# A closing layer norm moved from a stage of its own into the experts' stage

### What does this kernel compute?

```python
def reference(x, ...):
    for l in range(DEPTH):                                     # DEPTH = 1
        mix = token_mixer(x, w_in[l], b_in[l], ...)
        x = layer_norm(DEEPNORM_ALPHA * x + mix, ln1_g[l], ln1_b[l])
        ffn = moe_ffn(x, router_w[l], router_bias[l],          # 64 experts, top 8, hidden 256, and a shared one
                      exp_w_gate[l], exp_w_up[l], exp_w_down[l], sh_w_gate[l], sh_w_up[l], sh_w_down[l])
        x = layer_norm(DEEPNORM_ALPHA * x + ffn, ln2_g[l], ln2_b[l])
    return x

def layer_norm(x, g, b):
    mu = jnp.mean(x, axis=-1, keepdims=True)
    var = jnp.mean(jnp.square(x - mu), axis=-1, keepdims=True)
    return (x - mu) * lax.rsqrt(var + LN_EPS) * g + b
```

### What was edited?

The stage of the closing norm is gone. Its programs now follow the last item in the experts' block, and its semaphores belong to that stage. The loads of `acc` wait on SyncE for the two scatter semaphores. The rows are loaded into `merged`; ScalarE's throw-away output goes to `x_main[0]`, a gather buffer. Both VectorE passes work in place, and the first of them waits for `squared` (ScalarE has read the piece a second time) where it waited for `centred` (ScalarE has made the negative mean).

```diff
-def experts(nc, m, cst, io, scr, it, ln2):
+def experts(nc, m, cst, io, scr, it, ln2, merged, out):
...
+        norm = OutputNorm(a, merged, x_main[0], scr, ln2, out)
...
             def _(sp):
...
                 for name, row in (("gain", io["ln2_g"]), ("shift", io["ln2_b"])):
                     sp.dma_start(ln2[name][:, :], row.broadcast_to((P, D))).then_inc(ln2["loaded"], 16)
+                for j in range(2):
+                    sp.wait_ge(scattered[j], 32 * (loops + 1))
+                norm.load(sp)
+                norm.store(sp)
...
             def _(act):
...
                 turn(2 * loops + 1, 1, False, False, loops)
+                norm.statistics(act)
...
             def _(dve):
...
                 turn(2 * loops + 1, 1, False, False, loops)
+                norm.apply(dve)
...
-def output_norm(nc, m, scr, ln2, out):
-    with ExitStack() as stack:
-        a = Memory(nc, stack)
-        rows = a.sb("ln2_rows", [P, NT, D])
-        result = a.sb("ln2_out", [P, NT, D])
-        junk = a.sb("ln2_junk", [P, D])
...
-                for s in range(NT):
-                    if s:
-                        dve.wait_ge(centred, s)
-                    ch(dve.scalar_tensor_tensor(out=result[:, s, :], in0=rows[:, s, :], scalar=part(s, NEG_MEAN),
-                                                in1=ln2["gain"][:, :], op0=ALU.add, op1=ALU.mult))
...
+class OutputNorm:
+    def __init__(self, m, merged, junk, scr, ln2, out):
+        self.rows, self.junk, self.ln2 = merged, junk, ln2
...
+    def load(self, sp):
+        for s in range(NT):
+            sp.dma_start(self.rows[:, s, :], self.acc_d[:, s, :]).then_inc(self.ld[s], 16)
+
+    def store(self, sp):
+        for s in range(NT):
+            sp.wait_ge(self.ready, s + 1)
+            sp.dma_start(self.out_d[:, s, :], self.rows[:, s, :]).then_inc(self.stored, 16)
+        sp.wait_ge(self.stored, 16 * NT)
...
+    def apply(self, dve):
...
+        for s in range(NT):
+            if s:
+                dve.wait_ge(self.squared, s)
+            ch(dve.scalar_tensor_tensor(out=rows[:, s, :], in0=rows[:, s, :], scalar=part(s, self.NEG_MEAN),
+                                        in1=ln2["gain"][:, :], op0=ALU.add, op1=ALU.mult))
+            dve.wait_ge(self.root, s + 1)
+            ch.do(dve.reciprocal(part(s, self.SCALE), part(s, self.ROOT)))
+            dve.scalar_tensor_tensor(out=rows[:, s, :], in0=rows[:, s, :], scalar=part(s, self.SCALE),
+                                     in1=ln2["shift"][:, :], op0=ALU.mult, op1=ALU.add).then_inc(self.ready, 1)
...
-        experts(nc, m, cst, io, scr, it, ln2)
-        output_norm(nc, m, scr, ln2, out)
+        experts(nc, m, cst, io, scr, it, ln2, merged, out)
```

More of the change, by code:

```diff
@@ new lines, in _, with part, statistics, total @@
+                norm.apply(dve)
+class OutputNorm:
+    def __init__(self, m, merged, junk, scr, ln2, out):
+        self.rows, self.junk, self.ln2 = merged, junk, ln2
+        self.stats, self.agg = m.sb("ln2_stats", [P, 2, 6]), m.sb("ln2_agg", [P, NT, 8])
+        self.ld = [m.sem(f"ld_acc{s}") for s in range(NT)]
+        self.eps_ready, self.first_var, self.summed, self.centred, self.squared, self.root, self.ready, self.stored, self.dve_sem = (
+            m.sem("ln2_" + n) for n in ("eps", "first_var", "summed", "centred", "squared", "root", "ready", "stored", "dve_ch"))
+        self.acc_d = scr["acc"][0:L, :].rearrange("(p s) d -> p s d", s=NT)
+        self.out_d = out[0].rearrange("(p s) d -> p s d", s=NT)
+    SUM, NEG_MEAN, SQUARES, ROOT, SCALE, EPS = range(6)
+    def part(self, s, j):
+        return self.agg[:, s, j:j + 1]
+    def load(self, sp):
[6 more added lines that the diff above has]
+        sp.wait_ge(self.stored, 16 * NT)
+    def statistics(self, act):
+        part, rows, junk = self.part, self.rows, self.junk
+        act.wait_ge(self.eps_ready, 1)
+        def total(s):
+            act.wait_ge(self.ld[s], 16)
+            if s > 1:
+                act.wait_ge(self.squared, s - 1)
+            act.activation(junk, rows[:, s, :], ACT.Copy, accum_out=part(s, self.SUM)).then_inc(self.summed, 1)
+        def centre(s):
+            act.wait_ge(self.summed, s)
+            act.activation(part(s, self.NEG_MEAN), part(s, self.SUM), ACT.Copy, scale=-1.0 / D).then_inc(self.centred, 1)
+        def squares(s):
+            act.wait_ge(self.centred, s)
+            act.activation(junk, rows[:, s, :], ACT.Square, bias=part(s, self.NEG_MEAN), accum_out=part(s, self.SQUARES)).then_inc(self.squared, 1)
+        def root_of(s):
+            if s:
+                act.wait_ge(self.squared, s)
+                act.activation(part(s, self.ROOT), part(s, self.SQUARES), ACT.Sqrt, bias=part(0, self.EPS), scale=1.0 / D).then_inc(self.root, 1)
+            else:
+                act.wait_ge(self.first_var, 1)
+                act.activation(part(s, self.ROOT), part(s, self.SQUARES), ACT.Sqrt, bias=part(0, self.EPS)).then_inc(self.root, 1)
+        for s in range(1, NT):
+            total(s)
+            if s == 1:
+                root_of(0)
+            centre(s)
+            squares(s)
+            root_of(s)
+    def apply(self, dve):
+        part, rows, ln2 = self.part, self.rows, self.ln2
+        ch = Chain(dve, self.dve_sem)
+        dve.memset(part(0, self.EPS), LN_EPS).then_inc(self.eps_ready, 1)
+        dve.wait_ge(self.ld[0], 16)
+        for h in range(2):
+            ch(dve.bn_stats(self.stats[:, h, :], rows[:, 0, 512 * h:512 * h + 512]))
+        ch.sync()
+        ch.do(dve.bn_aggr(self.agg[:, 0, 6:8], self.stats[:, :, :]))
+        ch(dve.tensor_scalar(part(0, self.NEG_MEAN), self.agg[:, 0, 6:7], -1.0, 0.0, ALU.mult, ALU.add))
+        dve.tensor_copy(part(0, self.SQUARES), self.agg[:, 0, 7:8]).then_inc(self.first_var, 1)
+        ch.sync()
+        dve.wait_ge(ln2["loaded"], 32)
+        for s in range(NT):
+            if s:
+                dve.wait_ge(self.squared, s)
[5 more added lines that the diff above has]
+                                     in1=ln2["shift"][:, :], op0=ALU.mult, op1=ALU.add).then_inc(self.ready, 1)
```

### What does the profiler show before the change?

One profiled execution on the slowest core, in us unless ns is written; L12 is line 12 of the kernel. 1 busy time (PEld: TensorE's weight loads), 2 busy tenths in 40 slices (PEclk: granted clock), 3 DMA queues, 4 the chain that ended last, 5 costly groups with the idle time before them and its releaser, 6 DMA issues. The chain is left out here.

```text
span 2337.8 us, 40872 instructions
## 1 busy us (share of the span) xinstructions
PE 2163.0 (93%) x13673; PEld 1865.8 (80%) x13673; DVE 1149.6 (49%) x3352; ACT 823.5 (35%) x1585; POOL 596.9 (26%) x1047
## 2 busy tenths in 40 slices
PE   7769999999996869999899899999999999999992
PEld 7658889888875658888687689888888888888881
DVE  4833664564453642122457555555555455555544
ACT  4222553453442521111433033333333333333334
POOL 7146563000001300000101033333333333333330
PEclk8989999999995579999999899999999999999996
DMA  4122112112116211110341699999999999999985
GB/s 150 54 68 77 42 42 77 55 42 77 39 35 146 74 54 50 42 53 18 113 149 58 248 285 317 308 308 306 309 309 312 308 317 311 313 309 311 310 273 166
DMA packets 168193, 399.42 MB, mean 171 GB/s; under 512 B 17422, under 2 KB 93286, under 8 KB 150838
## 3 DMA queue, kind: packets, MB, share of 16 engines
q1 hardware_dynamic: 136272, 311.88, 37.3%
q0 software_dynamic: 31680, 86.52, 17.3%
q10 hardware_dynamic: 166, 0.05, 0.0%
HBM read 331.92 MB, written 66.49 MB: 170 GB/s over the span
## 5 line engine op out<-in xcount | busy, mean ns | idle before, releaser
L2291 PE MATMUL ps_gu<-xe,w_raw 128*128 128x160 f32 x4224 | 592.0, 301 | 0.0
L2291 PEld LDWEIGHTS ps_gu<-xe,w_raw 128*128 128x128 f32 x4224 | 577.9, 191 | 0.2
L2330 ACT ACTIVATE w_hi<-w_raw 128x1024 fp32r<-128x1024 f32 x132 | 132.3, 1049 | 296.9 <-DMA w_raw<-in_exp_w_down 296.9
L2373 DVE TENSOR_TENSOR w_lo<-w_raw,w_hi 128x1024 fp32r<-128x1024 f32 x132 | 155.8, 1222 | 150.8 <-ACT w_hi L2330 150.8
L2255 POOL DMA_INDIRECT scr_acc<-y_rest,out_idx x66 | 106.3, 1610 | 471.1 <-ACT y_rest L2350 471.1
L991 ACT ACTIVATE probs_both<-probs_both,o_stage 128x128 f32<-128x128 f32 (+1 forms) x192 | 86.3, 449 | 189.5 <-DVE o_stage L952 188.9
L2353 ACT ACTIVATE y_main<-ps_ye,gate 128x512 f32<-128x512 f32 x132 | 90.9, 688 | 113.0 <-PE ps_ye L83 113.0
L2255 POOL DMA_INDIRECT scr_acc<-y_main,out_idx x66 | 105.2, 1594 | 98.4 <-ACT y_main L2353 96.1
L1271 POOL TENSOR_TENSOR att_in<-att_in,att_wts 128x512 f32<-128x512 f32 x24 | 30.1, 1281 | 377.4 <-DVE att_wts L1238 377.4
L1586 DVE TENSOR_TENSOR e_idx_f<-ps_xt,e_neg_slot 128x2 f32<-128x2 f32 x64 | 10.2, 160 | 218.0 <-PE ps_xt L1577 217.9
L1567 DVE TENSOR_SCALAR e_sel<-e_slots,e_place 128x256 bf16<-128x256 bf16 x536 | 110.9, 282 | 0.0
(11 more groups left out here) (428 smaller groups left out, 4922.1 us busy)
## 6 DMA issues: line engine op xcount, KB each, us to landing
w_raw<-in_exp_w_gate SPq DMA_DIRECT2D x66, 1024.0 KB, 8.1
w_raw<-in_exp_w_up SPq DMA_DIRECT2D x66, 1024.0 KB, 7.3
w_raw<-in_exp_w_down SPq DMA_DIRECT2D x66, 1024.0 KB, 8.4
v_w_raw<-in_w_in SPq DMA_DIRECT2D x48, 256.0 KB, 2.7
qk_w_raw<-in_w_in SPq DMA_DIRECT2D x23, 512.0 KB, 4.6
states<-in_w_in SPq DMA_DIRECT2D x16, 512.0 KB, 4.1
merged<-in_x SPq DMA_DIRECT2D x14, 512.0 KB, 4.7
scr_att<-o_stage SPq DMA_DIRECT2D x24, 264.0 KB, 2.8
```

The source lines that it names most:

```text
L2291: ins = pe.matmul(ps_gu[:, 2 * w + c, 0:CAP], w3(raw[j][w])[:, k, P * c:P * c + P], xT[:, k, :], start=(k == 0), stop=(k == KD - 1))
L2330: act.activation(piece_of(hi[j], piece), piece_of(raw[j][DOWN], piece), ACT.Copy).then_inc(hi_made, 1)
L2373: tt(piece_of(lo[j], piece), piece_of(raw[j][DOWN], piece), piece_of(hi[j], piece).bitcast(F32), ALU.subtract).then_inc(lo_made, 1)
```

### How long did it take before?

| | before |
|---|---|
| median of 3 runs | 2339.8 us |
| the profiled execution's own time | 2339.52 us |
| its span | 2337.8 us |
| TensorE busy | 2163.0 us, 93% |
| VectorE busy | 1149.6 us, 49% |
| ScalarE busy | 823.5 us, 35% |
| GpSimd busy | 596.9 us, 26% |
| DMA | 399.42 MB, mean 171 GB/s |

### What happened to the run time?

The edit hardly moved the run time (-0.2%).

| | before | after |
|---|---|---|
| median, 12 runs each on the same chip | 2337.12 us | 2332.32 us |
| lowest and highest | 2334.42 to 2339.94 | 2330.61 to 2335.48 |
| span of the profiled execution | 2337.8 us | 2330.7 us |
| its own time | 2339.52 us | 2332.38 us |

The ratio is 0.998, with a 95% interval of 0.9971 to 0.9989: faster by 4.8 us, somewhere between 2.6 and 6.8.

What follows compares the result with a forecast made beforehand. Nothing is bound by arithmetic; one chain runs from the last scatter-add's landing through loads, ScalarE's statistics, VectorE passes and store. 2339.8 - 4.5 (seam between stages) + 0.9 (added wait) = 2336.2 us, 8 chances in 10 for 2333.0 to 2339.0.

Steps and rivals of the forecast that it cites:

- The saving at the seam: Between the last scatter-add's landing and the norm's first load: 4.6 us of GpSimd waits, block end, clearing and barrier; 4.5 saved.
- GpSimd's slow answer to a semaphore: Between the two stages: GpSimd is slow to answer, judged by 0.78 us from the end of ScalarE's eviction to its scatter.
- The landing as the moment that frees the loads: At the norm's start: SyncE waits for the last scatter-add's landing itself, and the loads go out 0.1 us after it.
- strongest way to a slower kernel: Scatters' semaphore near 2303 us, only about 1.4 us saved, wait 0.9, clearing and moved code 2: 2341.3 us; no own chance.
- The in-place wait: At the norm's last piece: the first VectorE pass waits for ScalarE's accumulator read, giving back 0.9 us; hidden for earlier pieces.
- Loads, stores and the clearing at the very end stay in number, so they cancel: In the norm and at the kernel's end: these keep their number, so they add nothing to the difference.
- the forecast of 3.6: For the whole change: 4.5 us saved between the two stages, less 0.9 us given back by the added VectorE wait.
- within 0.2%: Outcome for the whole kernel: time within 0.2% of before, given a chance of 0.66; the forecast was 0.15% faster.
- faster by over 0.2%: Outcome for the whole kernel: more than 0.2% faster than before, given a chance of 0.28.
- The starting point: The whole kernel's time before the change, taken as 2339.8 us, from which the saving was subtracted.

### Why was the prediction right in its direction and wrong in its size?

**The main cause.** The kernel is faster (2332.32 us after 2337.12) because the norm's loads no longer stand behind the end of the experts' block, and there above all behind the DRAIN instruction at the end of GpSimd's program, which takes 3.57 us after the last scatter-add has landed. From the issue of the last scatter-add to the first load 10.69 us passed before and 6.05 after, 4.64 us less. With the norm put back into its own stage, and all else of the change kept, the stretch was 10.93 us and the time 1.0007 of before. With the stage still merged but a drain of GpSimd alone put ahead of the loads, the stretch was 9.81 us and the ratio 1.0. So the drain is 3.6 of the 4.6 us, and the block's end, the clearing and the barrier are some 0.8. What lies ahead of the last scatter-add shows no part in it: from that moment on the changed kernel's profile is 4.73 us shorter, which is all of the 4.8 us but 0.1, and the 2.37 us by which the two profiles differ ahead of it are within the scatter of single profiles (3.6 us over six).

**The saving at the seam: right in size, wrong in part of its reason.** The prediction took 4.5 us from the seam, the time between the landing of the last scatter-add and the first load of the norm, and it was 4.64. It listed GpSimd's waits, the block's end, the clearing and the barrier, and not the drain, which is most of it. It named GpSimd's slow answer to a semaphore as a cause, from the 0.78 us between ScalarE's last eviction and the scatter-add. That step fell: GpSimd passed its wait 0.1 us after the landing, and it was the drain behind that wait which cost. The 0.78 us stand before an indirect DMA and are no measure of a bare wait. The size came out right because it was read as the whole stretch between two rows.

**The landing as the moment that frees the loads: right.** The prediction's strongest way to a slower kernel was that the scatters' semaphore comes near 2303 us, well after the landing at 2299.86 that the profile shows. In the changed kernel the loads went out at 2297.44 and the landing was at 2297.4. The Trainium skill, "Perfetto Trace Analysis", section "DMA Instruction — SWDGE (GPSIMD)", says that the end shown for such an instruction is the end of descriptor generation and not of the data's movement. By that rule, the trace agrees: the scatter-add is shown as 1.55 us and lands after 6.0.

**The in-place wait: right.** The prediction charged 0.9 us for the first VectorE pass of the last piece waiting for ScalarE's second reading. The stretch from ScalarE's first sum to the last pass grew from 21.93 to 22.82 us, by 0.89. With a second buffer and the earlier wait it was 21.94 again. For the earlier pieces the wait was indeed hidden under ScalarE's pace: from its second reading of the last piece but one to that of the last it took 2.87 us in both profiles.

**"Loads, stores and the clearing at the very end stay in number, so they cancel": wrong, by 1.0 us.** The prediction put this term at nothing. The last pass to the end of the span took 6.34 us before and 5.56 after, since the last store landed after 2.6 us and not after 3.6; why it did stays open. The first load to the first sum was another 0.20 us shorter (5.08 and 4.88; 4.88 to 5.08 over the six profiles). With the 0.14 us that the seam gave beyond the 4.5, the missed terms are -0.14, -0.20 and -0.78 us: 1.1 of the 1.2 us between the forecast of 3.6 and the measured 4.8, which is itself known only as 2.6 to 6.8. It is this term, and not the starting point, that moved the outcome out of the middle of "within 0.2%": 3.6 us are 0.15% of the time, and 4.8 are 0.2%, on the border to "faster by over 0.2%".

**The starting point: wrong by 2.7 us.** The first term of the sum, 2339.8 us, was the median of three runs that span 2.87 us, and it was taken as exact. Over 12 runs the kernel before has 2337.12 us, and the two highest of the 12 are among those three, which was bad luck. Of the 3.9 us between 2336.2 and 2332.32 this term is 2.7 and the forecast of the change 1.2. Both were needed to put 2332.32 below the lower bound of 2333.0: the forecast -3.6 us from 2337.12 gives 2333.5, and -4.8 us from 2339.8 gives 2335.0; laid round either of these, a range as wide (3.2 us down, 2.8 up) would have held 2332.32.

### What carries over to other kernels?

In this kernel a stage that ends in scatters issued by GpSimd hid a drain of 3.57 us behind its last wait, and a drain is not counted as busy time: read the control instructions at the block's end before you call a gap a barrier. Where the next stage needs only the data, let its queue wait for the scatters' own semaphore and leave the drain beside it. When a change is worth 0.2%, a base of three runs that scatter by 0.12% is a term of the sum like any other. Reusing the input's buffer for the output makes the writer wait for the last reader of the input; here that cost 0.9 us on the last piece and nothing on the others.

### What was not expected of the hardware?

- GpSimd's drain after indirect DMAs took 3.570 us in four kernels and 3.572 us in a fifth, though both scatters had landed and the last one was issued 6 us earlier. Put right behind the last scatter-add it took 8.3 us and ended 1.9 us after the landing, and the next drain took 0.05 us. What GpSimd does in it stays open. At the end of the block before the experts', with two gathers just issued, its drain took 8.6 to 9.6 us in the six profiles; there it cost nothing, as VectorE's program ended later.
- The last store of 512 KB landed 1.0 us later (3.6 against 2.6 us) in all three kernels whose norm had its own stage, with a tail of single packets behind the bulk (25 and 8 GB/s after about 390 in the kernel before). An instruction packet was fetched in the same microseconds. The Trainium skill, "Runtime: NRT & Kernel Launch", section "Instruction fetch mechanics", says that sequencers refill their instruction memory in blocks through DMA queues of their own, and that the cost is mostly hidden. By that rule, the trace shows such a packet, and no run here shows whether it was what delayed the store.
- The moment of the last scatter-add differs by up to 3.6 us between profiles (2290.29 to 2293.89), even between kernels with the same experts' block, so a difference of two spans (7.1 us here) is not the effect of a change (4.8 us between the medians).
